# Decode attention on TensorE: cached scores and values laid by head into groups of 32 array columns

## The chip, the cores and the metric

The kernel runs as one program on the 8 cores of a Trainium2 chip, cores 0 to 3 on one die and 4 to 7 on the other. Each core has a matrix engine (TensorE, PE in the profile, with its weight loads as PEld), VectorE (DVE), ScalarE (ACT), GpSimd (POOL) and a queue that issues DMAs (SP). The metric is device time in microseconds (us) of the slowest core. The cores don't talk to each other, each computes its own share.

## What is computed

One layer of a hybrid encoder, for 2048 prompt frames and 32 decode frames. The part that matters here is differential attention of the decode frames over 4096 cached frames and their own 32. There are 4 heads; each has two maps (q1/k1 and q2/k2, 64 wide) and one value of 128:

```
s = einsum('bqhd,bkhd->bhqk', q, k) * (DIFF_DK ** -0.5)      # 8 maps
p = softmax(s).reshape(B, 4, 2, Lq, Lk)
a = p[:, :, 0] - lam * p[:, :, 1]
o = einsum('bhqk,bkhv->bqhv', a, v)
o = rms_normalize(o, 1e-5) * subln_w * (1 - lambda_init)
```

Prompt frames go through the same formula with a mask by blocks of 64. After that come an output projection, norms, a squared-ReLU MLP and the residuals.

## The kernel before

Each core owns 256 prompt frames and 4 decode frames (`OWN_DEC` = 4). The program has three stages: `projections` (0 to about 495 us), `attention` (to about 707) and `out_and_ffn`. All matmuls are in f32 or, split in a high and a low part, in fp32r. An f32 matmul shows as two records in the trace, an fp32r matmul and a transpose as one.

`attention` is written as one loop over steps `s` (78 of them). Every engine walks the same steps in its own program, and semaphores tie them together. The order on an engine is the order in the code.

Prompt part: step `s` (below 64) scores one block of up to 512 keys for one of 8 units (head, tile of 128 queries) and one of its two maps; maps alternate from step to step. `scores` (line 1274) issues three fp32r matmuls of 64 rows (rows 0 to 63 of the array for map 0, 64 to 127 for map 1) into one of three PSUM banks, `SB[s % 3]`. `maximum` on VectorE (L1122) takes the row maxima, `probs` on ScalarE (L1036) the exponentials, which frees the bank for step `s + 3`. Later steps scale map 2 on GpSimd (L1011), join the two maps on VectorE (L1160), turn the result by 128x128 transposes (L1284), copy it (L1045) and multiply with values (`times_v`, L1303, two records for each 128 keys). At a unit's end its output is normed (L1073, L1075, L1015, L1167 `mixd`) and turned (L1292). ScalarE and GpSimd also split the next head's keys (L1027, L1003).

Decode part, laid between the prompt steps:

- `qbd` (`dec_q`, L1179 and L1184) holds, for each head `j`, a 128x64 matrix of queries that is zero outside that head's columns: columns 0 to 31 are map 1 and 32 to 63 map 2, four of each per head. It is cleared and filled ahead of the loop.
- `dec_score(b, j)` (L1315) multiplies the cached keys of block `b` (512 keys) and head `j` with `qbd[:, j]`. The four heads of a block accumulate into the same 64 partitions of bank 6 or 7, in four steps one after another (`dec_score_at`). Block 0 runs ahead of the loop; blocks 1 to 8 begin at steps 0, 4, ... 28. Block 8 is the core's new 32 keys. After each block follow a maximum (L1203) and an exponential (L1067) over 64 partitions.
- Steps 33 to 35 compute the factors of all blocks; `dco` scales the probabilities (L1250).
- `dec_turn_probs` (L1330, L1326; steps 36 to 39 and 43 to 47) multiplies each 128 keys of the 64 rows with `pick`, a 64x16 matrix of ones that at once turns them and adds map 1 and map 2 of a row. `sgn` holds 1 for map 1 and minus lambda for map 2.
- `dec_with_v` (L1336, steps 41 to 73) multiplies the 16 turned rows (all heads) with all 512 value columns into 16 partitions of bank 6, 33 times. Of this 16x512 result only each head's own 4x128 part counts.
- Behind it ScalarE copies the 16x512 (L1098), TensorE turns it by four transposes (L1364), ScalarE squares and copies the heads' parts by eight small operations (L1105), and a sum over partitions (L1368), GpSimd's power (L1017) and one VectorE operation (L1255) write `mixT`. Then the third stage begins with L1469.

On SP the loads of a head's prompt keys (`k_raw`, L960), prompt values, cached keys (L262) and cached values (L970) stand in one fixed order; `load_vc(b)` waits until score block `b - 1` is complete (`d_s`).

Of the kernel before, what the change touches and what calls it, by code (L numbers as in the profile page):

```python
# [7 lines left out]
ALU = mybir.AluOpType  # L8
# [4 lines left out]
P = 128  # L13
# [125 lines left out]
def build_program():  # L139
# [22 lines left out]
    pick_d = given("pick", (2 * DEC, 16))  # L162
# [23 lines left out]
    pick = keep("pick", [P, HEADS * OWN_DEC])  # L186
# [83 lines left out]
def projections(nc, sch, g, at):  # L270
# [101 lines left out]
    with nc.Block() as block:  # L372
        @block.sync
        def _(sp):
# [22 lines left out]
            sp.dma_start(g["pick"][0:2 * DEC, :], g["pick_d"]).then_inc(s_const, 16)  # L397
# [436 lines left out]
def attention(nc, g, at):  # L834
# [11 lines left out]
    DB, R, A, KEYS, NCH = DEC_BLOCKS + 1, 2 * DEC, HEADS * OWN_DEC, PAST + DEC, PAST // P  # L846
# [20 lines left out]
    oall = place("dec_o", [A, N])  # L867
# [5 lines left out]
    qbd, pd = slot2("dec_q", [P, HEADS, R]), slot2("dec_probs", [R, KEYS])  # L873
# [17 lines left out]
    d_oc, d_ot, d_ss, d_mo, d_ro, d_mix = (sem(f"d_{n}") for n in ("all_o_copied", "o_turned", "sumsq", "meansq", "rstd", "normed"))  # L891
# [8 lines left out]
    dec_score_at = {s + j: (b, j) for b, s in enumerate(dec_start) if b for j in range(HEADS)}  # L900
# [50 lines left out]
    with nc.Block() as block:  # L951
# [68 lines left out]
        def _(act):  # L1020
# [37 lines left out]
            for s in range(STEPS):  # L1058
# [53 lines left out]
        def _(dve):  # L1112
# [80 lines left out]
            for s in range(STEPS):  # L1193
# [29 lines left out]
                if s == 6:  # L1223
# [4 lines left out]
                    steps(dve, nc.vector.memset(sgn[:], 1.0))  # L1228
                    steps(dve, nc.vector.tensor_copy(sgn[DEC:R, :], nlam[DEC:R, :]))
# [30 lines left out]
        def _(pe):  # L1260
# [46 lines left out]
            def dec_score(b, j):  # L1307
                if j == 0:
                    pe.wait_ge(d_q, 1)
                    if b < DEC_BLOCKS:  # L1310
                        pe.wait_ge(d_k[b], 16)
                    if b >= 2:
                        pe.wait_ge(d_exp, b - 1)
                keys = kc[b][:, j, :] if b < DEC_BLOCKS else kTd[:, j * DEC:(j + 1) * DEC]
                last = nc.tensor.matmul(DS[b % 2][0:R, 0:dwidth(b)], qbd[:, j, :], keys, start=(j == 0), stop=(j == HEADS - 1))  # L1315
                if j == HEADS - 1:
                    last.then_inc(d_s, 1)

            def dec_turn_probs(b):
# [4 lines left out]
                if b == DEC_BLOCKS:  # L1324
                    c = NCH * A // 2
                    nc.tensor.matmul(DT[0:DEC, c:c + A], pd[:, PAST:KEYS], pick[0:R, :], start=True, stop=True).then_inc(d_t, 1)  # L1326
# [7 lines left out]
            def dec_with_v(n, rows, v):  # L1334

                return nc.tensor.matmul(DO[0:A, :], adT[0:rows, n * A:(n + 1) * A], v, start=(n == 0), stop=(n == NCH))  # L1336

            for j in range(HEADS):
                dec_score(0, j)
            for s in range(STEPS):  # L1340
                if s < UNITS * SUB:
                    scores(s)
                if s in dec_score_at:
                    dec_score(*dec_score_at[s])
# [16 lines left out]
                if s == DEC_NEW + 2:  # L1361
                    pe.wait_ge(d_oc, 1)
                    for j in range(HEADS):
                        last = nc.tensor.transpose(DOT[:, j * A:(j + 1) * A], oall[:, j * HD:(j + 1) * HD], ident[0:A, 0:A])  # L1364
# [368 lines left out]
```

## Time and profile before

| what | us |
|---|---|
| median of 3 runs | 971.99 |
| the runs | 971.64 to 974.78 |
| profiled execution, slowest core (5) | 979.4 |
| shortest core in that execution (2) | 965.9 |
| TensorE busy | 902.6 (92%) |
| VectorE busy | 439.3 (45%) |
| ScalarE busy | 337.3 (34%) |
| GpSimd busy | 193.1 (20%) |

The profile is of one execution on its slowest core. Busy time of TensorE is a sum of modelled durations, longer than the distance between two starts; for the price of an instruction the starts are the better guide. The granted clock is a share of full speed, 1.00 for 2.4 GHz and 0.50 for 1.2 GHz. "x2" at the end of a row of the timeline means that two records of one kind which touch or overlap are merged into it. What stands in brackets is idle time before an instruction and what released it.

### The profile page before, as it was taken

Reading aid. Unit: us, or ns where it says so; the run is one execution under the profiler, and the core shown is the slowest. Engines: PE = TensorE matmul, PEld = TensorE weight load, DVE = VectorE, ACT = ScalarE, POOL = GpSimd, SP = SyncE. Lnnn points to the kernel's source line nnn. Section 1 sums busy time; section 2 is a strip of 40 time slices with the busy share of each in tenths; the row PEclk is TensorE's granted clock in tenths of the full one; section 3 lists DMA queues with packets and bytes.
Section 4 is the critical chain, followed back from the end, with each engine's and each line's share of the span. In section 5 each row is a group of like instructions: output and inputs, shape, how many; then the busy total and the mean of one; then the engine's idle time right before and its main releaser. Section 6 shows DMA issues by size and latency. Waiting matters only on the chain. (4 is left out here: it accounts for less than half of the span.)

```text
span 979.4 us, 14914 instructions; the slowest of 8 cores (965.9 to 979.4 us)
## 1 busy us (share of the span) xinstructions
PE 902.6 (92%) x4752; PEld 709.4 (72%) x4752; DVE 439.3 (45%) x737; ACT 337.3 (34%) x705; POOL 193.1 (20%) x211
## 2 busy tenths in 40 slices
PE   4899999999999999999979989998695999899994
PEld 3788888877888888777624557543394999899994
DVE  4744444434422222242356664445246677733312
ACT  4512222213321122034146553344364355533320
POOL 0222222230111111211103433123214222200000
PEclk9899999999999999999979995999797999988886
DMA  8522222027444444384046160602362355555401
GB/s 261 170 68 59 59 56 56 18 53 230 99 99 112 108 104 103 105 269 148 1 132 217 56 204 1 215 1 87 87 215 87 102 169 172 170 165 172 137 36 44
DMA packets 49752, 113.75 MB, mean 116 GB/s; under 512 B 6352, under 2 KB 28496, under 8 KB 46480
## 3 DMA queue, kind: packets, MB, share of 16 engines
q1 hardware_dynamic: 49680, 112.81, 39.2%
q8 instruction: 43, 0.70, 0.3%
q14 instruction: 29, 0.24, 0.1%
HBM read 101.64 MB, written 11.16 MB: 115 GB/s over the span
## 5 line engine op out<-in xcount | busy, mean ns | idle before, releaser
L745 PE MATMUL bank<-w_hi,rows_hi 128*128 128x512 f32 (+1 forms) x616 | 248.2, 403 | 11.2 <-DVE w_lo L240 11.2
L745 PE MATMUL bank<-w_hi,rows_lo 128*128 128x512 f32 (+1 forms) x616 | 243.2, 395 | 0.0
L745 PE MATMUL bank<-w_lo,rows_hi 128*128 128x512 f32 (+1 forms) x616 | 243.1, 395 | 0.0
L745 PEld LDWEIGHTS bank<-w_hi,rows_hi 128*128 128x128 f32 (+1 forms) x616 | 113.4, 184 | 39.5 <-issue 12.0
L745 PEld LDWEIGHTS bank<-w_hi,rows_lo 128*128 128x128 f32 (+1 forms) x616 | 113.0, 183 | 30.2
L745 PEld LDWEIGHTS bank<-w_lo,rows_hi 128*128 128x128 f32 (+1 forms) x616 | 113.5, 184 | 27.6
L1574 PE MATMUL bank<-cols_hi,w_hi 128*128 128x260 f32 x320 | 93.9, 294 | 15.3 <-DVE cols_lo L1520 6.5
L240 DVE SCALAR_TENSOR_TENSOR w_lo<-w_raw,gains,w_hi 128x512 fp32r<-128x512 f32 x120 | 84.0, 769 | 44.3 <-ACT w_hi L228 44.3
L483 POOL TENSOR_TENSOR rotated<-cos_term,sin_term 128x512 f32<-128x512 f32 (+1 forms) x40 | 52.1, 1301 | 237.0 <-DVE sin_term L648 237.0
L1574 PE MATMUL bank<-cols_lo,w_hi 128*128 128x260 f32 x320 | 92.3, 288 | 0.0
L1574 PE MATMUL bank<-cols_hi,w_lo 128*128 128x260 f32 x320 | 92.3, 288 | 0.0
L1611 PE MATMUL bank<-hidden_hi,w_hi 128*128 128x260 f32 x256 | 77.9, 304 | 6.1 <-PE bank L1611 3.3
L626 DVE TENSOR_TENSOR rows_lo<-x,rows_hi 128x1024 fp32r<-128x1024 f32 (+1 forms) x34 | 40.7, 1196 | 87.1 <-ACT rows_hi L531 87.1
L1036 ACT ACTIVATE probs<-bank,minus_maxima 128x512 f32<-128x512 f32 (+1 forms) x80 | 47.0, 590 | 89.9 <-DVE minus_maxima L1122 80.8
L1611 PE MATMUL bank<-hidden_lo,w_hi 128*128 128x260 f32 x256 | 77.2, 302 | 0.0
L1611 PE MATMUL bank<-hidden_hi,w_lo 128*128 128x260 f32 x256 | 77.2, 302 | 0.0
L228 ACT ACTIVATE w_hi<-w_raw,gains 128x512 fp32r<-128x512 f32 x120 | 75.5, 711 | 4.3 <-DMA w_raw<-wblk 4.3
L1574 PEld LDWEIGHTS bank<-cols_hi,w_hi 128*128 128x128 f32 x320 | 62.1, 194 | 18.1 <-issue 17.9
L237 DVE TENSOR_TENSOR w_lo<-w_raw,w_hi 128x1024 fp32r<-128x1024 f32 x40 | 47.4, 1240 | 61.3 <-ACT w_hi L228 61.3
L641 DVE SCALAR_TENSOR_TENSOR cos_term<-bank,rstd,rope 128x512 f32<-128x512 f32 (+1 forms) x40 | 30.0, 749 | 91.5 <-PE bank L745 91.4
L547 ACT ACTIVATE v<-bank,rstd_valid 128x512 f32<-128x512 f32 x30 | 20.7, 689 | 146.2 <-PE bank L745 145.9
L1122 DVE TENSOR_REDUCE minus_maxima<-bank 128x1 f32<-128x512 f32 (+1 forms) x64 | 43.1, 674 | 51.4 <-PE bank L1274 49.2
(179 smaller groups left out, 1326.0 us busy)
## 6 DMA issues: line engine op xcount, KB each, us to landing
w_raw<-wblk SPq DMA_DIRECT2D x100, 512.0 KB, 8.5
x<-xt SPq DMA_DIRECT2D x32, 512.0 KB, 6.4
cache_kT<-kct SPq DMA_DIRECT2D x8, 1024.0 KB, 13.3
cache_v<-vct SPq DMA_DIRECT2D x8, 1024.0 KB, 13.9
rope<-rope SPq DMA_DIRECT2D x34, 144.0 KB, 6.1
kt_scratch<-kT_out SPq DMA_DIRECT2D x16, 256.0 KB, 3.3
v_scratch<-v SPq DMA_DIRECT2D x16, 256.0 KB, 4.4
k_raw<-kt_scratch SPq DMA_DIRECT2D x4, 1024.0 KB, 6.7
```

The source lines that it names most:

```text
L228: last = nc.scalar.activation(w_hi[i][:, c], w_raw[i][:, c], ACT.Copy, scale=1.0 if gain is None else gain)
L237: last = nc.vector.tensor_tensor(out=w_lo[i][:, c], in0=w_raw[i][:, c], in1=w_hi[i][:, c].bitcast(F32), op=ALU.subtract)
L240: last = nc.vector.scalar_tensor_tensor(out=w_lo[i][:, c], in0=w_raw[i][:, c], scalar=gain, in1=w_hi[i][:, c].bitcast(F32), op0=ALU.mult, ...
L483: nc.gpsimd.tensor_tensor(out=rn[nr % 3][0:r, :], in0=t1[nr % 2][0:r, :], in1=t2[nr % 2][0:r, :], op=ALU.add).then_inc(s_rot, 1)
L547: nc.scalar.activation(v_out(n)[0:r, :], Z[n % 4][0:r, :], ACT.Copy, scale=rv[0:r, tile:tile + 1]).then_inc(s_pv, 1)
L626: nc.vector.tensor_tensor(out=rows_lo[v % 3][:, :, 0:r], in0=x[v % 3][:, :, 0:r], in1=rows_hi[v % 3][:, :, 0:r].bitcast(F32), op=ALU.subtr ...
L641: nc.vector.scalar_tensor_tensor(out=t1[nr % 2][0:r, :].rearrange("p (m d) -> p m d", d=d), in0=Z[n % 4][0:r, :].rearrange("p (m d) -> p m ...
L745: last = nc.tensor.matmul(Z[n % 4][0:r, :], l[:, k, 0:r], w[:, k * N:(k + 1) * N], start=(k == 0 and q == 0), stop=(k == KT - 1 and q == 2))
L1036: last = nc.scalar.activation(p[u % 2][:, c, b * N + c0:b * N + c1], SB[x % 3][:, c0:c1], ACT.Exp, bias=nm[u % 2][:, c, b:b + 1], accum_ou ...
L1122: nc.vector.tensor_reduce(out=nm[u % 2][:, c, b:b + 1], in_=SB[x % 3][:, 0:w], axis=AX.X, op=ALU.max, negate=True).then_inc(s_nm, 1)
L1574: last = nc.tensor.matmul(out[:, 0:COLS], w, r, start=(k == 0 and q == 0), stop=(k == KT - 1 and q == 2))
L1611: last = nc.tensor.matmul(PB[n % 4][:, 0:COLS], w, r, start=(k == 0 and q == 0), stop=(k == FT - 1 and q == 2))
```

## The change

- `qbd` becomes 128x32 for each head: 4 columns of map 1, 4 of map 2, 24 zero columns. `dec_score(b)` issues the four heads' matmuls in one step, each without accumulation, into partitions 32j to 32j + 31 of the bank. Maxima, exponentials and factors then run over 128 partitions, of which 8 in each 32 carry a row.
- `pick` becomes 128x16 with the ones where the rows now stand, and has two more columns from which `sgn` is made in one VectorE operation. The turning matmuls take 128 rows for 64.
- `dec_with_v` becomes four matmuls, one for each head: 4 stationary columns, 128 value columns, into partitions 32j to 32j + 3 and columns 0 to 127 of bank 6.
- `oall` becomes 128x128, is cleared once ahead of the loop, and filled by four copies of 4 partitions; one 128x128 transpose turns it, and two ScalarE operations (a strided square and a strided copy) take the place of eight.

```diff
-    dec_score_at = {s + j: (b, j) for b, s in enumerate(dec_start) if b for j in range(HEADS)}
+    dec_score_at = {s: b for b, s in enumerate(dec_start) if b}
@@ ScalarE
-                    nc.scalar.activation(oall[:], DO[0:A, :], ACT.Copy).then_inc(d_oc, 1)
+                    act.wait_ge(d_oz, 1)
+                    for j in range(HEADS):
+                        q = slice(j * G, j * G + OWN_DEC)
+                        last = nc.scalar.activation(oall[q, :], DO[q, 0:HD], ACT.Copy)
+                    last.then_inc(d_oc, 1)
...
-                        for j in range(HEADS):
-                            q = slice(j * OWN_DEC, (j + 1) * OWN_DEC)
-                            last = nc.scalar.activation(out[:, q], DOT[:, j * A + j * OWN_DEC:j * A + (j + 1) * OWN_DEC], func)
-                        last.then_inc(done, 1)
+                        nc.scalar.activation(out[:].rearrange("p (j q) -> p j q", j=HEADS),
+                                             DOT[:, 0:P].rearrange("p (j q) -> p j q", j=HEADS)[:, :, 0:OWN_DEC], func).then_inc(done, 1)
@@ VectorE
             steps(dve, nc.vector.memset(qbd[:], 0.0))
+            nc.vector.memset(oall[:], 0.0).then_inc(d_oz, 1)
...
-                    rows, col = slice(c * DK, (c + 1) * DK), c * DEC + j * OWN_DEC
+                    rows, col = slice(c * DK, (c + 1) * DK), c * OWN_DEC
...
-                    steps(dve, nc.vector.memset(sgn[:], 1.0))
-                    steps(dve, nc.vector.tensor_copy(sgn[DEC:R, :], nlam[DEC:R, :]))
+                    steps(dve, nc.vector.scalar_tensor_tensor(out=sgn[:], in0=pick[:, A + 1:A + 2], scalar=nlam[:],
+                                                              in1=pick[:, A:A + 1], op0=ALU.mult, op1=ALU.add))
@@ TensorE
-            def dec_score(b, j):
-                if j == 0:
...
-                last = nc.tensor.matmul(DS[b % 2][0:R, 0:dwidth(b)], qbd[:, j, :], keys, start=(j == 0), stop=(j == HEADS - 1))
-                if j == HEADS - 1:
-                    last.then_inc(d_s, 1)
+            def dec_score(b):
...
+                for j in range(HEADS):
+                    keys = kc[b][:, j, :] if b < DEC_BLOCKS else kTd[:, j * DEC:(j + 1) * DEC]
+                    last = nc.tensor.matmul(DS[b % 2][j * G:(j + 1) * G, 0:dwidth(b)], qbd[:, j, :], keys, start=True, stop=True)
+                last.then_inc(d_s, 1)
...
-                    last = nc.tensor.matmul(DT[:, c:c + A], pd[:, n * P:(n + 1) * P], pick[0:R, :], start=True, stop=True)
+                    last = nc.tensor.matmul(DT[:, c:c + A], pd[:, n * P:(n + 1) * P], pick[:, 0:A], start=True, stop=True)
...
-                return nc.tensor.matmul(DO[0:A, :], adT[0:rows, n * A:(n + 1) * A], v, start=(n == 0), stop=(n == NCH))
+                for j in range(HEADS):
+                    last = nc.tensor.matmul(DO[j * G:j * G + OWN_DEC, 0:HD], adT[0:rows, n * A + j * OWN_DEC:n * A + (j + 1) * OWN_DEC],
+                                            v[:, j * HD:(j + 1) * HD], start=(n == 0), stop=(n == NCH))
+                return last
...
-                    for j in range(HEADS):
-                        last = nc.tensor.transpose(DOT[:, j * A:(j + 1) * A], oall[:, j * HD:(j + 1) * HD], ident[0:A, 0:A])
-                    last.then_inc(d_ot, 1)
+                    nc.tensor.transpose(DOT[:, 0:P], oall[:], ident[:]).then_inc(d_ot, 1)
```

## Rows read from the trace of the kernel before

**Rows 1.** Spans and mean granted clocks of the cores.

```profile
core 5: 979.4 us, clock 0.930
```

**Rows 2.** Windows of core 5: busy us, instructions per engine; clock; DMA.

```profile
core 5: us, PE busy (x) PEld busy (x) DVE busy (x) ACT busy (x) POOL busy (x), PEclk, DMA share, GB/s
497.80:503.90 6.10, 6.07 (x8) 1.58 (x8) 3.51 (x6) 1.56 (x4) 0.00 (x0) 0.58 0.08 26
503.90:526.30 22.40, 22.40 (x62) 8.04 (x61) 14.18 (x37) 13.11 (x39) 5.88 (x5) 1.00 0.64 203
526.30:577.40 51.10, 50.52 (x225) 27.42 (x224) 30.02 (x63) 28.81 (x87) 19.59 (x18) 1.00 0.59 184
577.40:608.90 31.50, 27.92 (x119) 21.96 (x118) 15.32 (x43) 14.10 (x45) 10.24 (x9) 0.62 0.05 22
608.90:673.40 64.50, 64.27 (x283) 32.39 (x283) 31.35 (x74) 26.81 (x86) 14.56 (x15) 1.00 0.35 113
673.40:701.00 27.60, 22.67 (x88) 10.56 (x86) 10.77 (x14) 7.84 (x16) 7.10 (x5) 0.81 0.01 5
sum 203.20, PE 193.85 PEld 101.95 DVE 105.14 ACT 92.23 POOL 57.38; mean PE 32.31 PEld 16.99 DVE 17.52 ACT 15.37 POOL 9.56
```

**Rows 3.** Line 1274: instructions, ns min/median/max, first and last start.

```profile
L1274 PE MATMUL bank<-k_hi,q_hi x64: 393/493/792, 503.9 to 670.0; 64*128 64x512 f32 x56, 64*128 64x384 f32 x8
```

**Rows 4.** Waits of TensorE, 503 to 705: us in total, times, longest.

```profile
PE bank L1292 <- DVE mixd L1167: 5.5, 4, 2.9
PE bank L1284 <- DVE probs L1160: 3.4, 3, 2.3
```

**Rows 5.** Timeline of TensorE near 523: start us, us, line, shapes.

```profile
522.49 0.49 PE L1274 MATMUL bank<-k_hi,q_hi 64*128 64x512 f32 x1
...
523.38 1.07 PE L1315 MATMUL bank<-cache_kT,dec_q 128*64 128x512 f32 x2
...
524.38 0.49 PE L1274 MATMUL bank<-k_hi,q_hi 64*128 64x512 f32 x1
```

**Rows 6.** Timeline of TensorE near 582.

```profile
581.80 0.50 PE L1274 MATMUL bank<-k_hi,q_hi 64*128 64x512 f32 x2
582.14 0.40 PE L1274 MATMUL bank<-k_lo,q_hi 64*128 64x512 f32 x2
582.37 0.40 PE L1274 MATMUL bank<-k_hi,q_lo 64*128 64x512 f32 x2
```

**Rows 7.** Timeline of TensorE near 614.

```profile
613.62 0.50 PE L1274 MATMUL bank<-k_hi,q_hi 64*128 64x512 f32 x1
...
613.63 0.50 PE L1330 MATMUL bank<-pick,dec_probs 64*128 64x16 f32 x3
...
614.63 1.03 PE L1336 MATMUL bank<-cache_v,dec_probsT 128*16 128x512 f32 x2
```

**Rows 8.** Groups by form, TensorE, 497 to 705: busy us, mean ns.

```profile
L1315 PE MATMUL bank<-cache_kT,dec_q 128*64 128x512 f32 x64 | 36.2, 658 | 3.6 <-DVE dec_q L1184 3.6
```

**Rows 9.** Timeline of TensorE from 609.7; the last row begins a step.

```profile
609.72 1.03 PE L1336 MATMUL bank<-cache_v,dec_probsT 128*16 128x512 f32 x2
610.69 1.16 PE L1303 MATMUL bank<-v_head,probsT 128*128 128x128 f32 x8
611.77 0.50 PE L1274 MATMUL bank<-k_hi,q_hi 64*128 64x512 f32 x1
```

**Rows 10.** Timeline ahead of the loop.

```profile
497.83 6.17 PE L1315 MATMUL bank<-cache_kT,dec_q 128*64 128x512 f32 x8 [3.60 <-DVE dec_q L1184]
...
498.22 1.28 DVE L1189 TENSOR_TENSOR q_lo<-diff_qT,q_hi 128x512 fp32r<-128x512 f32 x2
```

**Rows 11.** Timeline behind the loop.

```profile
701.51 0.57 ACT L1098 ACTIVATE dec_o<-bank 16x512 f32<-16x512 f32 x1
...
704.02 2.91 POOL L1017 TENSOR_TENSOR dec_rstd<-dec_meansq,minus_half 128x16 f32<-128x16 f32 x1 [1.72 <-ACT dec_meansq L1109]
```

**Rows 12.** Cached keys issued at 502.2 and 502.7: time to landing.

```profile
DMA to landing us min/median/max: 13.1/14.2/15.3
```

More of the change, by code:

```diff
@@ L161, in build_program @@
     ident_d = given("ident", (P, P))
-    pick_d = given("pick", (2 * DEC, 16))
+    pick_d = given("pick", (P, HEADS * OWN_DEC + 2))
     lam_d = given("lam", (1, 4 * DK))
@@ L185, in build_program @@
     subw = keep("subw", [P, HD])
-    pick = keep("pick", [P, HEADS * OWN_DEC])
+    pick = keep("pick", [P, HEADS * OWN_DEC + 2])
     nlam = keep("minus_lambda", [P, 1])
@@ L396, in _ @@
             load_rope(1)
-            sp.dma_start(g["pick"][0:2 * DEC, :], g["pick_d"]).then_inc(s_const, 16)
+            sp.dma_start(g["pick"][:], g["pick_d"]).then_inc(s_const, 16)
             sp.dma_start(g["subw"][:], g["subln_d"].to_broadcast([P, HD])).then_inc(s_const, 16)
@@ L866, in attention @@
     dtop, dlt, dr, sgn = (place(f"dec_{n}", [R, 1]) for n in ("top", "row_sum", "row_factor", "sign"))
-    oall = place("dec_o", [A, N])
+    oall = place("dec_o", [P, HD])
     od, osq, dmo, dro = (place(f"dec_{n}", [P, A]) for n in ("oT", "oT_squares", "meansq", "rstd"))
@@ L872, in attention @@
     slot2 = Place(nc, g["slot_at"] + 2 * g["SLOT_BYTES"])
-    qbd, pd = slot2("dec_q", [P, HEADS, R]), slot2("dec_probs", [R, KEYS])
+    qbd, pd = slot2("dec_q", [P, HEADS, G]), slot2("dec_probs", [R, KEYS])
     adT = slot2("dec_probsT", [P, (NCH + 1) * A])
@@ L890, in attention @@
     d_t, d_ev, d_av, d_od, d_sq = (sem(f"d_{n}") for n in ("turned", "turned_copied", "times_v", "o_copied", "squares"))
[L891 removed]
+    d_oz, d_oc, d_ot, d_ss, d_mo, d_ro, d_mix = (sem(f"d_{n}") for n in ("all_o_cleared", "all_o_copied", "o_turned", "sumsq", "meansq", "rstd", "normed"))
     BELOW, SUMS, RECIPROCAL, FACTORS = range(SUB, SUB + 4)
@@ L1305, in times_v @@
                 last.then_inc(s_av, 1)
-            def dec_score(b, j):
-                if j == 0:
[L1309 to L1314, printed above, removed]
-                last = nc.tensor.matmul(DS[b % 2][0:R, 0:dwidth(b)], qbd[:, j, :], keys, start=(j == 0), stop=(j == HEADS - 1))
-                if j == HEADS - 1:
-                    last.then_inc(d_s, 1)
+            def dec_score(b):
+                pe.wait_ge(d_q, 1)
+                if b < DEC_BLOCKS:
+                    pe.wait_ge(d_k[b], 16)
+                if b >= 2:
+                    pe.wait_ge(d_exp, b - 1)
+                for j in range(HEADS):
+                    keys = kc[b][:, j, :] if b < DEC_BLOCKS else kTd[:, j * DEC:(j + 1) * DEC]
+                    last = nc.tensor.matmul(DS[b % 2][j * G:(j + 1) * G, 0:dwidth(b)], qbd[:, j, :], keys, start=True, stop=True)
+                last.then_inc(d_s, 1)
             def dec_turn_probs(b):
@@ L1325, in dec_turn_probs @@
                     c = NCH * A // 2
-                    nc.tensor.matmul(DT[0:DEC, c:c + A], pd[:, PAST:KEYS], pick[0:R, :], start=True, stop=True).then_inc(d_t, 1)
+                    nc.tensor.matmul(DT[0:DEC, c:c + A], pd[:, PAST:KEYS], pick[:, 0:A], start=True, stop=True).then_inc(d_t, 1)
                     return
@@ L1697 @@
     ident = np.eye(P, dtype=np.float32)
-    pick = np.zeros((2 * DEC, HEADS * OWN_DEC), np.float32)
-    for i in range(HEADS * OWN_DEC):
-        pick[i, i] = pick[DEC + i, i] = 1.0
+    pick = np.zeros((HEADS, P // HEADS, HEADS * OWN_DEC + 2), np.float32)
+    for j in range(HEADS):
+        for q in range(OWN_DEC):
+            pick[j, q, j * OWN_DEC + q] = pick[j, OWN_DEC + q, j * OWN_DEC + q] = 1.0
+    pick[:, :, -2] = 1.0
+    pick[:, OWN_DEC:2 * OWN_DEC, -2:] = (0.0, 1.0)
+    pick = pick.reshape(P, -1)
     lam = np.concatenate([np.asarray(v) for v in (lambda_q1, lambda_k1, lambda_q2, lambda_k2)], axis=1)
```

7 lines of the change are left out of this document (3 added, 4 removed).

## The prediction

> **What bounds the kernel now.** I began with the spans and clocks of the cores: the profiled execution is 979.4 us on its slowest core, core 5 [rows 1], and the median of the three runs is 971.99 us. The change touches one stage only, the attention, so next I cut that stage with the table of windows [rows 2]. Its six stretches are the first decode score block (497.8 to 503.9), steps 0 to 11 of the step loop (to 526.3), steps 12 to 31 (to 577.4), steps 32 to 40 (to 608.9), steps 41 to 63 (to 673.4), and steps 64 to the end (to 701.0). TensorE (PE) is busy 193.9 of 203.2 us, while VectorE is busy 105.1 and ScalarE 92.2: the stage runs at TensorE's pace. The steps can be counted because line 1274 issues one prompt score per step, 64 of them, from 503.9 to 670.0 [rows 3]. The waits of TensorE agree: inside the loop it waits 5.5 us for `mixd` and 3.4 us for `probs`, and hardly for anything else [rows 4]. So a microsecond taken off TensorE in the loop counts until ScalarE's and VectorE's chains come late. These are the next bound.
>
> What one step costs is read from starts, not from modelled durations. In a step that has nothing but its prompt score and one decode score, the prompt score starts at 522.49, the decode score at 523.38, the next step at 524.38 [rows 5]: 1.89 us, of which 0.89 is the prompt score and 1.00 the decode score. A decode score is two records of 0.50 us, each sweeping 512 columns.
>
> The row on which the forecast hangs is this [rows 6]. At 581.80 two matmuls of line 1274 start in one merged row (x2), then two at 582.14, two at 582.37. These are the prompt scores of steps 34 and 35. They lie on rows 0 to 63 and 64 to 127 of the array, and both took the time of one. The order in the queue is three of step 34, then three of step 35, so the second score did not wait for the first. A second case: at 613.62 a prompt score on the upper rows starts, and at 613.63 the turning matmuls of line 1330, on the lower rows [rows 7]. Matmuls on disjoint parts of the array thus run together here, single-pass (fp32r) and two-record (f32) ones alike. No row shows this for parts that are disjoint in columns.
>
> **The change, part by part.**
>
> 1. Decode scores (line 1315). Before, one matmul of 64 columns in each of four steps, accumulating; after, four matmuls of 32 columns in one step, each in its own partitions. There are 64 records over the cached keys, 36.2 us by duration [rows 8]. If the four run together as in [rows 6], a block costs two slots of 0.50 plus small offsets. I take 1.15 us instead of 4.0. The price is bounded by 1.0 (full overlap) and 4.0 (none).
>    The prompt scores' mode changes also get fewer. The first record after a change comes 0.34 us after its predecessor (581.80 to 582.14), otherwise 0.23 (582.14 to 582.37) [rows 6]. Three of four steps lose one such pair, about 0.2 us.
>
> 2. Values (line 1336). Before, 512 columns in two records: 609.72 to 610.69, 0.97 us. After, eight records of 128 columns. The nearest row is line 1303: eight records of 128 columns from 610.69 to 611.77, 0.135 us each [rows 9]. Together: 2 x 0.135, offsets, and the mode change: I take 0.47, a saving of 0.5 for each of 33 groups. Serial: 8 x 0.135 + 0.1 = 1.18, a loss of 0.2 each.
>    The Trainium skill ("TensorEngine Tiling (Array Packing)", Instruction Overhead) puts about 60 cycles on each matmul and advises against taking the tiling factor from a dimension that is already small. As an estimate from that page, six more records at 60 cycles are 0.15 us a group, 5 us in all where nothing overlaps. This is near the serial price above, and would be hidden in the other case.
>
> 3. Turning matmuls (line 1330). They go from 64 rows to all 128. In one step they lay wholly beside a prompt score [rows 7]. This cover is lost: their eight records then cost up to the 1.0 us between 613.63 and 614.63. I take +1.0 (bounds 0 and 2).
>
> 4. Ahead of the loop and behind it. `dec_q` has half the bytes to clear and the new clearing of `dec_o` is of that half's size, so the wait for `dec_q` (3.60 us [rows 10]) stays. The larger `pick` load is early and small. The sign becomes one VectorE operation for two. At the end one ScalarE copy of 0.57 us becomes four of 4 partitions (no row; bounds 0.57 and 1.1), four transposes become one, eight small ScalarE operations become two. All of it lies between 701.5 and the POOL power at 704.0, which with its 2.91 us is untouched [rows 11]. It is on the path; I take 0, bounds -0.6 and +0.6. SP's queue gains no instruction, and its cached-value loads wait for score blocks that now end earlier. The key load of a block lands 13.1 to 15.3 us after issue [rows 12]. The block first used at step 12 is issued at 502.2, so it lands between 515.3 and 517.5, and step 12 can't score it sooner.
>
> Now the sum, with what comes late next:
> - 497.8 to 526.3. Block 0 runs at the half clock: eight records took 6.1 us, two slots 1.7. The first prompt score needs `q_lo`, which VectorE has by 499.5 [rows 10], so it can start at about 499.6. Blocks 1 to 3 save 3 x 2.85 = 8.6, mode changes 2.4, together with block 0 15 us. But VectorE was busy 14.2 us and ScalarE 13.1 in steps 0 to 11 [rows 2]; starting at 501 with about 0.2 us of handing over per step they need until about 517.5, when the keys are there too. I take 8.5.
> - 526.3 to 577.4. 16 decode scores at 1.1 (with mode change) become four blocks of 1.15: 17.6 - 4.6 = 13. That leaves 38 us of TensorE over 30.0 of VectorE, so TensorE still leads. Each of some three heads' ends will wait more for `mixd` and `probs`: 4 us. I take 9.
> - 577.4 to 608.9. Nothing is removed. 0.
> - 608.9 to 673.4. 23 value groups x 0.5 = 11.5; 3 back in waits, 1 for part 3. I take 7.5.
> - 673.4 to 701.0. Ten groups x 0.5 = 5, but TensorE is idle 4.9 us here [rows 2] in waits for VectorE and POOL. I take 3.
> Sum 28 us. The granted clock takes some back: it was 0.62 in 577.4 to 608.9 although TensorE was busy 27.9 of 31.5 us [rows 2], with waits just before. More waits make more such stretches. A further 8 us at half clock costs 4. Net 24 us: 979.4 - 24 = 955.4 for the profiled execution. The same 2.45% off the median gives 948.
>
> **Rivals.**
> *The queue holds heads back in order.* The two records of one head use the same columns, so if no matmul may pass another, the next head's first record starts with this head's second. Eight slots become five. A block costs 2.5 and a value group 5 x 0.135 + 0.1 = 0.78. By stretch, less what comes late, that gives 7 + 5 + 4 + 1.5 = 17.5 less 1.5 for the clock, 16 us: 956. The Trainium skill states this order ("TensorE: Matmul & The Clock Gate", Part 3, The mechanism): matmuls start and end in program order. Against it stand [rows 6], where the second step's first matmul started with the first step's first. Chance 0.12.
> *Column groups take turns (slower).* Row halves read different partitions. Column groups would read four streams from the same partitions, and no row shows that. Then the scores save only mode changes, 3 us; 33 value groups cost 0.21 more each, 7; part 3 costs 1. Net +5: 977. It turns to a loss once a short record costs over 0.12 us (0.97 / 8). The change would then not do what it says. Chance 0.15.
> *The clock takes the gain.* Tiles overlap, but with shorter sweeps the clock is at its half level (1.2 of 2.4 GHz) in the turning steps 43 to 47 and in the thin steps of 12 to 31, some 28 us more, each costing half. 24 - 14 = 10: 962. For it speaks the 0.62 of steps 32 to 40; against it that the clock was 1.00 in both stretches before [rows 2]. Chance 0.12.
>
> **How the numbers follow.** Forecast 0.58, in order 0.12, turns 0.15, clock 0.12, something unforeseen 0.03. 0.3% is about 2.9 us and about what a measurement of this kernel tells from no change. Faster: 0.58 + 0.12 + 0.10 = 0.80. Slower: 0.12 of the turns case. Same: 0.08, the rest of it and of the others. Range: without new waits or clock loss the sum is 11 (VectorE's 14.2 us from 501) + 13 + 11.5 + 5 = 40.5, so 931. Upwards it takes in both faster rivals and ends short of the turns case at 971. Outside lie 0.15 for turns and 0.05.
>
> **What would show it.** After, the four score matmuls of a block should start within 0.1 us of each other and the next record of another kind about 1.1 us later; 2.5 means in order, 4.0 means turns. A value group should last about 0.45 us, not 0.8 or 1.2. Step 12 should begin near 517, and step 32 near 560 instead of 577.4. Waits for `mixd` and `probs` should grow from 8.9 to some 15 us. The clock table should show whether steps 12 to 31 and 41 to 47 stay at 1.00. The prediction is wrong if column groups take turns, or if ScalarE and VectorE hand over more slowly than 0.2 us a step.

## The result and the profile after

The kernel with the change takes 976.54 us (median of 6 runs, 975.52 to 992.22), the kernel before, run beside it, 972.52. The ratio is 1.0035, 95% interval 1.002 to 1.005: slightly slower, where 948.0 was forecast in a range of 931 to 971. Medians here are over all executions, while ratios and their intervals leave out the executions in which the cores of a die ran at a lower granted clock than the others and took longer.

The profiled execution of after, spans and mean granted clocks of two cores:

```profile
core 2: 973.2 us, clock 0.904
core 5: 973.9 us, clock 0.898
```

That these spans lie below the 979.4 us of [rows 1] says nothing of the attention: in its third stage core 5 of before has a stretch at a granted clock of 0.81 (861 to 967 us) that after doesn't have; core 2 of before is without it and has 965.9 us. So the comparison is made inside the attention, on core 5, by stretches of steps as in [rows 2]. The starts of the prompt scores set the bounds. The table of windows of after (us, busy us of PE, PEld, DVE, ACT, POOL with their instructions, granted clock, DMA share, GB/s):

```profile
core 5: us, PE busy (x) PEld busy (x) DVE busy (x) ACT busy (x) POOL busy (x), PEclk, DMA share, GB/s
498.60:521.90 23.30, 20.71 (x65) 9.36 (x61) 15.86 (x37) 12.16 (x37) 5.09 (x4) 0.50 0.57 181
521.90:576.50 54.60, 48.09 (x223) 32.12 (x223) 30.26 (x66) 28.86 (x87) 19.79 (x18) 0.74 0.59 191
576.50:608.20 31.70, 27.97 (x118) 22.72 (x117) 15.02 (x44) 14.23 (x46) 9.80 (x9) 0.62 0.01 4
608.20:681.70 73.50, 71.08 (x413) 45.95 (x413) 31.20 (x72) 26.08 (x84) 14.56 (x15) 0.66 0.32 101
681.70:706.00 24.30, 16.35 (x154) 11.67 (x153) 11.12 (x16) 8.67 (x19) 7.11 (x5) 0.76 0.01 2
```

| part | before, us (clock) | after, us (clock) | forecast | measured |
|---|---|---|---|---|
| start of step 12 | 526.3 (1.00) | 521.9 (0.50) | -8.5 | -4.4 |
| steps 12 to 31 | 51.1 (1.00) | 54.6 (0.74) | -9 | +3.5 |
| steps 32 to 40 | 31.5 (0.62) | 31.7 (0.62) | 0 | +0.2 |
| steps 41 to 63 | 64.5 (1.00) | 73.5 (0.66) | -7.5 | +9.0 |
| step 64 to the copies of the decode output (701.51, 706.35) | 28.1 | 24.65 | -3 | -3.45 |

The clock of the first line is that of steps 0 to 11. These steps themselves took 23.3 us for 22.4; step 12 begins sooner because block 0 is short and began 1.1 us earlier.

The sum is +4.85 us, and the copies do start 4.84 us later. Three stretches that ran wholly at 1.00 now run at 0.50, 0.74 and 0.66. A clock of c over a length L is 2 x (1 - c) x L at the lower of the two levels (1.2 of 2.4 GHz): 23.3 + 28.4 + 50.0 = 102 us more, where the forecast charged 8 us.

The work itself became as short as forecast. The timeline of TensorE in after, where the clock is full:

```profile
541.99 1.06 PE L1319 MATMUL bank<-cache_kT,dec_q 128*32 128x512 f32 x8
...
609.11 0.40 PE L1340 MATMUL bank<-cache_v,dec_probsT 128*4 128x128 f32 x8
609.45 1.16 PE L1306 MATMUL bank<-v_head,probsT 128*128 128x128 f32 x8
...
612.64 1.07 PE L1333 MATMUL bank<-pick,dec_probs 128*128 128x16 f32 x8
613.64 0.40 PE L1340 MATMUL bank<-cache_v,dec_probsT 128*4 128x128 f32 x8
```

Eight records of the four heads (x8) end 1.06 us after the first began, where [rows 5] had two records in 1.07 and three more steps of the same. A value group starts 0.34 us ahead of the next line's work, where [rows 9] had 0.97. The eight turning records take 1.00 us, now uncovered. Over the whole stage, by form:

```profile
L1340 PE MATMUL bank<-cache_v,dec_probsT 128*4 128x128 f32 x256 | 16.0, 334 | 0.0
L1319 PE MATMUL bank<-cache_kT,dec_q 128*32 128x512 f32 x64 | 12.9, 889 | 3.5 <-DVE dec_q L1187 3.5
```

The cached scores have 12.9 us of busy time for the 36.2 of [rows 8], half clock included. What the same rows look like at the lower clock, ahead of the loop and in steps 0 to 3:

```profile
496.73 1.94 PE L1319 MATMUL bank<-cache_kT,dec_q 128*32 128x512 f32 x8 [3.49 <-DVE dec_q L1187]
498.60 0.79 PE L1277 MATMUL bank<-k_hi,q_hi 64*128 64x512 f32 x1
...
500.17 1.93 PE L1319 MATMUL bank<-cache_kT,dec_q 128*32 128x512 f32 x8
```

A block takes 1.87 us (496.73 to 498.60), a prompt score 1.57 (498.60 to 500.17). Before, block 0 was eight records in one unbroken row of 6.17 us [rows 10], and the clock was 1.00 behind it [rows 2].

The waits of TensorE in after, 497 to 712:

```profile
PE bank L1295 <- DVE mixd L1169: 13.2, 6, 3.3
PE bank L1287 <- DVE probs L1162: 5.2, 3, 2.6
```

`mixd` and `probs` together are 18.4 us for the 8.9 of [rows 4]. The 15 forecast was near. So the waits don't explain the missing 33 us; the clock is the suspect. Behind the loop, from the first copy (706.35) to the power (709.11) it is 2.76 us, before 2.51: +0.25, inside the bounds of 0.6.

### The profile page after: what moved, and what is told of

It reads as the page before. It is cut to its first block and busy times, and to the rows that moved or that the text cites. A ratio compares the mean times of both kernels' runs of the same rounds, so it can differ in the third digit from the quotient of the medians.

```text
span 973.9 us, 15301 instructions; the slowest of 8 cores (972.9 to 973.9 us)
## 1 busy us (share of the span) xinstructions
PE 885.1 (91%) x4947; PEld 720.3 (74%) x4947; DVE 439.1 (45%) x737; ACT 336.5 (35%) x702; POOL 192.1 (20%) x211
## 5 line engine op out<-in xcount | busy, mean ns | idle before, releaser
L1614 PE MATMUL bank<-hidden_hi,w_hi 128*128 128x260 f32 x256 | 72.9, 285 | 5.9 <-PE bank L1614 3.3
L1614 PE MATMUL bank<-hidden_hi,w_lo 128*128 128x260 f32 x256 | 72.4, 283 | 0.0
L1614 PE MATMUL bank<-hidden_lo,w_hi 128*128 128x260 f32 x256 | 72.1, 282 | 0.0
L620 DVE TENSOR_REDUCE sumsq<-x_squares 128x128 f32<-128x1024 f32 (+1 forms) x17 | 32.4, 1905 | 72.8 <-ACT x_squares L519 72.7
```

The lines of the kernel that those rows point to most:

```text
L620: nc.vector.tensor_reduce(out=ssum[v % 2][:, 0:r], in_=sq[:, :, 0:r].rearrange("p k n -> p n k"), axis=AX.X, op=ALU.add).then_inc(s_ssum, 1)
L1614: last = nc.tensor.matmul(PB[n % 4][:, 0:COLS], w, r, start=(k == 0 and q == 0), stop=(k == FT - 1 and q == 2))
```

## The experiments

Ratios are to the kernel before, run beside each one. Lines of the code are those of the changed kernel. "Full" and "half" are the two levels of the clock, 2.4 and 1.2 GHz. A "unit" is one head and one tile of 128 queries. Each expectation has theories of its own under its letters.

**Which half of the change.** The scores' part alone (values, copies and output turning as before):

```diff
-                for j in range(HEADS):
-                    last = nc.tensor.matmul(DO[j * G:j * G + OWN_DEC, 0:HD], adT[0:rows, n * A + j * OWN_DEC:n * A + (j + 1) * OWN_DEC],
-                                            v[:, j * HD:(j + 1) * HD], start=(n == 0), stop=(n == NCH))
-                return last
+                return nc.tensor.matmul(DO[0:A, :], adT[0:rows, n * A:(n + 1) * A], v, start=(n == 0), stop=(n == NCH))
```

This is the product with values, against the changed kernel.

> The change's score part alone (four heads' scores in one step, 32 columns each; 128-row turning); the product with values stays 16x512 as before. Theory A (the granted clock takes the gain): the new kernel reached step 41 at 608.2 us against 608.9 before, having begun the scores 1.1 us earlier; so the score part alone saves TensorE about 25 us and gives all of it back in a half-level clock from 492 to 533 and after the waits for mixd at steps 20 and 28. Total 972 to 973 us, within 0.3% of before; steps 41 to 63 at full clock again and 64 to 66 us long. Theory B (the rearranged order costs by itself, the clock is incidental): slower than before by the whole 3 to 4 us, 976.

971.46 us, ratio 0.9995 (0.9973 to 1.0017). And the values' part alone on the scores of before (four steps, 64 columns):

> The change's value part alone: four matmuls of 4x128 in own partitions for each 128 keys, its copies and transpose; decode scores and turning as before. Theory A: until step 40 as before (clock 1.00 from 503 to 583); from step 41 each group takes 0.34 us for 0.97, TensorE gets ahead of ScalarE and VectorE, waits for mixd at steps 44, 52 and 60 and falls to the half clock after each wait: steps 41 to 63 take 70 to 74 us for 64.5, total 976 to 980. Theory B (the value part is a gain, the loss comes from the scores): 955 to 960.

989.98 us (median of 4; the two that enter the ratio took 979.60 and 980.16), ratio 1.0088 (1.0059 to 1.0117). The windows of the first, core 2, then of the second, core 5:

```profile
498.00:521.90 23.90, 21.58 (x68) 9.28 (x60) 16.57 (x38) 12.58 (x38) 5.10 (x4) 0.50 0.53 177
521.90:576.50 54.60, 47.83 (x221) 32.02 (x222) 30.18 (x68) 28.89 (x88) 19.83 (x18) 0.74 0.59 193
...
608.20:673.00 64.80, 64.78 (x283) 32.85 (x283) 31.56 (x74) 27.06 (x87) 14.63 (x15) 1.00 0.35 114
```

```profile
526.30:577.40 51.10, 50.14 (x234) 28.50 (x232) 29.03 (x68) 28.92 (x89) 15.92 (x14) 1.00 0.57 172
...
608.90:682.00 73.10, 70.45 (x401) 45.61 (x402) 30.90 (x73) 25.99 (x84) 14.55 (x15) 0.64 0.31 101
```

Each part lowers the clock in its own steps and nowhere else: the scores in steps 0 to 31 (0.50 and 0.74), the values in steps 41 to 63 (0.64). The first breaks even, the second costs more than it saves. The two ratios don't add up to the 1.0035 of both parts; that of the values rests on two executions.

**Is it the added wait?** Each unit's `turn_out` and its copy on ScalarE a step later, ahead of the turning of probabilities, so that `mixd` is there:

```diff
-                if (w := unit(s, OUT)) is not None:
-                    turn_out(w)
+                if (w := unit(s, OUT + 1)) is not None:
+                    turn_out(w)
```

> The new kernel, with the turning of a unit's output (and ScalarE's copy of it) one step later on TensorE, ahead of that step's turning of probabilities: TensorE has one more prompt score to do before it needs mixd. Nothing is left out. Theory A (a wait at each unit's end drops the clock): the waits for mixd shrink from 13.2 us to under 6, the half-level stretches after steps 44, 52 and 60 vanish, steps 41 to 63 take 50 to 58 us for 73.5, and the total falls to 955 to 962. Theory C (too little work in the array for the full clock, waits or not): the half-level stretches stay and the total stays within 3 us of 976.5. Theory B: no change.

974.62 us, ratio 1.002 (1.000 to 1.004). The waits of core 2 in 497 to 712, then its windows:

```profile
PE bank L1287 <- DVE probs L1162: 12.0, 6, 3.3
PE bank L1295 <- DVE mixd L1169: 4.6, 3, 3.0
```

```profile
608.00:640.00 32.00, 32.00 (x184) 22.32 (x182) 11.16 (x29) 10.31 (x33) 4.79 (x5) 0.63 0.51 165
640.00:680.00 40.00, 33.68 (x286) 21.36 (x278) 21.42 (x52) 20.23 (x60) 11.30 (x12) 0.91 0.15 54
```

The wait for `mixd` fell as expected, from 13.4 us on core 2 of after to 4.6, but that for `probs` grew from 6.1 to 12.0: the edit moved the waits more than it removed them. Behind 640 the half stretches shrink. And from 608 to 640 TensorE shows no idle time at all (32.00 busy of 32.00), while the granted clock is 0.63. So the clock can be low without a wait beside it; how much the waits contribute, this run doesn't settle.

**Does it need a gap at all?** The 32-column scores, one head in each of four steps, as the scores stood before:

```diff
-    dec_score_at = {s: b for b, s in enumerate(dec_start) if b}
+    dec_score_at = {s + j: (b, j) for b, s in enumerate(dec_start) if b for j in range(HEADS)}
```

> The new kernel with the decode scores again one head a step in four steps, each still 32 columns wide into its own partitions. Nothing overlaps among the four, so TensorE is as busy in time as before, with half the columns of a score. Theory A in the form 'time without gaps keeps the clock': steps 0 to 31 as before, clock 1.00 from 503 to 583, step 41 at 608 to 609; the loss of the value part stays, total 976 to 980. Theory C (columns in use count): the clock stays at half in steps 0 to 12 although TensorE is never idle, and step 41 comes after 615.

997.87 us, ratio 1.0281 (1.0253 to 1.0310). Windows of core 2, steps 0 to 11, then to the transposes of steps 13 and 14, then on:

```profile
497.07:537.47 40.40, 40.40 (x65) 12.07 (x61) 14.66 (x39) 13.99 (x40) 8.71 (x8) 0.50 0.56 194
537.47:545.30 7.83, 7.83 (x15) 2.72 (x14) 3.30 (x5) 2.23 (x6) 0.17 (x1) 0.51 0.66 204
545.30:560.00 14.70, 14.70 (x68) 7.96 (x68) 6.36 (x18) 6.50 (x20) 0.00 (x0) 1.00 0.01 2
```

TensorE is busy for 48 us without a gap, and the clock stays at half; twelve steps take 40.4 us for the 22.4 of [rows 2]. This looked like a question of columns: 64 before, 32 now. The Trainium skill ("TensorE: Matmul & The Clock Gate", Loop structure matters more than you think) says that back-to-back matmuls keep the engine warm and that waits let it go cold. These 48 us of back-to-back work didn't raise the clock. Whether such work keeps a full clock is another question, and the runs with spread heads behind fillers, further down, agree with the Trainium skill there: 22.0 us at 1.00. That waits let the clock fall fits `fill_pre`, below: full until a wait of 0.95 us ahead of 504.96, half from 506 on.

**Fillers.** The next runs add f32 matmuls into a bank that is overwritten or idle. They compute nothing that is used:

```diff
+            def filler(out, n, rows=qdT[0]):
+                for _ in range(n):
+                    nc.tensor.matmul(out[:], ident[:], rows[:], start=True, stop=True)
```

One in each of the 64 steps, `filler(SB[x % 3], 1)` ahead of the scores:

> The new kernel plus one matmul without use (f32, 128x128 by 512 columns, 1.0 us at full clock) in each of the 64 score steps, into that step's own score bank ahead of its scores. Theory C (the granted clock follows how much of the array is in use, and it takes the gain): the clock is 1.00 from about 505 us on through steps 1 to 31 and again in 41 to 63, and 64 us of added work cost little: total 975 to 990. If the clock were only incidental: 1030 or more.

1009.0 us in one execution (cores 986.7 to 1007.5), above the 975 to 990 of theory C. Windows of core 4, then the fillers' group of that core by form:

```profile
500.00:600.00 100.00, 98.95 (x402) 47.53 (x401) 52.50 (x125) 48.84 (x147) 28.77 (x27) 0.96 0.45 148
600.00:620.00 20.00, 20.00 (x67) 14.15 (x66) 5.20 (x11) 5.62 (x16) 5.20 (x5) 0.50 0.00 1
620.00:700.00 80.00, 78.39 (x529) 43.17 (x529) 33.25 (x84) 31.00 (x97) 14.68 (x16) 1.00 0.27 93
```

```profile
L1266 PE MATMUL bank<-diff_qT,ident 128*128 128x512 f32 x128 | 74.1, 663 | 0.0
```

74.1 us of added work lengthen core 4, the shortest, by 13.5 us (986.7 for 973.2 in after), and the longest, core 0, by 34.6: the clock and waits that TensorE had anyway pay for the rest. The stretch of 600 to 620, turning steps, stays at half although TensorE is never idle there and a filler stands in every step. Three fillers ahead of the loop only:

```diff
+            pe.wait_ge(d_k[0], 16)
+            filler(SB[0], 3, kc[0][:, 0, :])
             dec_score(0)
```

> The new kernel plus three such matmuls ahead of the first decode score, where TensorE waits 3.5 us for dec_q. Theory C with a memory (raising the clock takes a lot of array in use, holding it takes less): the clock is back at 1.00 by about 502 and holds through steps 0 to 19, which were at half level until 533; step 13 begins near 518 to 520 for 525.3, total 969 to 972. Without such a memory the clock falls again within some us and the total is 976 to 979.

977.53 us, ratio 1.0024 (0.9991 to 1.0058). The clock is full from about 499 on, and is lost again near 506. Windows of core 2, then its wait (us in total, times, longest) in 500 to 522:

```profile
500.28:507.70 7.42, 6.47 (x37) 2.32 (x33) 4.81 (x11) 4.49 (x13) 0.00 (x0) 0.88 0.86 308
...
513.30:520.60 7.30, 4.83 (x12) 2.45 (x10) 6.25 (x18) 3.85 (x13) 2.31 (x2) 0.50 0.36 82
```

```profile
PE bank L1281 <- ACT probs L1036: 4.7, 4, 1.6
```

At full clock TensorE now outruns ScalarE: it waits for `probs`, which frees the score bank, four times and 4.7 us, and the clock falls. The sum had allowed "about 0.2 us of handing over per step" for this, 2.4 us in twelve steps. So the short block 0 does cost the clock its early rise, but giving that rise back alone gains nothing: 977.53 us for the 976.54 of after.

**A version with both.** `late_out`, the three ahead, four at step 36 into idle bank 6, and two ahead of the scores of steps 29, 37, 45, 53 and 61:

```diff
+                if x % SUB == (OUT + 1) % SUB and x > SUB + OUT:
+                    filler(SB[x % 3], 2)
...
+                if s == DEC_TURN:
+                    pe.wait_ge(d_exp, DB)
+                    filler(DO, 4)
```

> late_out with the three matmuls ahead of the loop, four at step 36 (where TensorE waits for the factors and for mixd) and two ahead of the scores of steps 29, 37, 45, 53 and 61. Theory C: the half-level stretches 491 to 531, 583 to 607 and 614 to 638 shrink to under 12 us each; 17 us of added work return 25 to 35: total 950 to 962. If filling cannot hold the clock in the turning steps 37 to 40 and 43 to 48: 965 to 975.

962.19 us (median of 5; the four that enter the ratio took 953.38 to 964.45), ratio 0.9812 (0.9760 to 0.9865), six cores at 947.7 to 950.6 in the profile. Against it the kernel before with four fillers at step 36, and the kernel before with all of these edits but the three ahead:

> The kernel before plus four such matmuls at step 36 alone, in place of an idle stretch of 3 us. Theory C: the clock does not fall at 585, or is back by 600, and 24 us at half level become under 12: total 962 to 968 for 972 to 974. If the turning and transposing steps 37 to 40 pull the clock down by themselves: 973 to 976.

> The kernel before with late_fill's other edits (turning of the output a step later, four added matmuls at step 36, two ahead of the scores of steps 29, 37, 45, 53, 61), without the three ahead of the loop, as its clock is full from 503 on anyway. It asks whether late_fill gains by the clock alone. If the layout in column groups is worth its overlap once the clock is held: this one gains only at the stretch 585 to 609, up to 10 us, and pays 14 us of added work, total 970 to 980, so clearly behind late_fill. If the treatment of the clock alone gives the gain: 953 to 960.

977.16 us, ratio 1.0016 (0.9972 to 1.0060), and 973.03 us, ratio 0.9986 (0.9945 to 1.0028). The first only shortened the half stretch of steps 32 to 40, in the second it is gone on seven of eight cores. Steps 0 to 11, 12 to 31, 32 to 40 and 41 to 63 of the version with both, core 0, and nearly the same stretches of the kernel before with the same edits:

```profile
497.54:517.88 20.34, 15.64 (x65) 7.10 (x61) 14.19 (x35) 12.12 (x37) 5.10 (x4) 0.72 0.68 218
517.88:571.28 53.40, 47.56 (x227) 30.76 (x227) 30.96 (x66) 29.03 (x87) 19.93 (x18) 0.79 0.55 183
571.28:595.60 24.32, 23.57 (x131) 16.23 (x130) 16.27 (x42) 13.39 (x42) 10.39 (x9) 1.00 0.07 22
595.60:656.90 61.30, 59.46 (x443) 36.76 (x442) 33.96 (x77) 27.84 (x91) 14.57 (x15) 0.94 0.37 121
```

```profile
500.00:578.00 78.00, 77.59 (x305) 38.06 (x304) 45.53 (x107) 44.49 (x133) 24.95 (x22) 1.00 0.60 183
578.00:608.00 30.00, 29.44 (x155) 19.01 (x156) 20.11 (x51) 14.80 (x45) 12.99 (x13) 1.00 0.16 57
608.00:680.00 72.00, 67.85 (x279) 32.39 (x277) 30.10 (x71) 28.11 (x85) 16.14 (x16) 1.00 0.28 80
```

Steps 32 to 40 take 24.3 us for 31.7, and steps 41 to 63 take 61.3 for 73.5, with six of the fillers in each. On the kernel before, the same edits gain nothing that can be measured, though it is at 1.00 throughout. So with the clock held in steps 32 to 63 the layout is worth 15.6 us between these two core 0's (963.3 to 947.7), and 16.8 between the medians of all cores (966.2 to 949.4). 8.7 us of the first lie between the starts of steps 41 and 63 (66.5 to 57.8 us). Steps 12 to 31 aren't shorter, 53.4 us at 0.79 for the 52.3 of the kernel before with the same edits.

Six more fillers, in steps 1, 3, ... 11:

> late_fill with one more added matmul ahead of the scores of steps 1, 3, 5, 7, 9 and 11 each. Late_fill had the full clock from 496 but lost it again at 503 to 506 and 510 to 534. Theory C: the clock now holds through steps 0 to 13, 6 us of work return about 10: ratio to before 0.974 to 0.978, half-level time between 500 and 540 under 10 us. If the early steps are bound by ScalarE and VectorE: 0.981 to 0.984.

957.86 us (median of 4), ratio 0.9814 (0.9743 to 0.9886): no more than without them. Its window of 500 to 520 on core 3 has a clock of 0.96 for 0.76, the one of 520 to 575 has 0.80 for 0.78. Even so its steps 0 to 11 take 20.9 us there (499.13 to 520.01), where the forecast had about 18, so the clock isn't all that these steps lack.

**Columns or unbroken work?** The same version with fillers of 32 columns:

```diff
-                    nc.tensor.matmul(out[:], ident[:], rows[:], start=True, stop=True)
+                    nc.tensor.matmul(out[0:G, :], ident[:, 0:G], rows[:], start=True, stop=True)
```

> late_fill with the same 17 added matmuls, as long in time, but 32 of 128 columns wide (the first 32 columns of the identity, 32 output partitions). Theory C (the clock follows how much of the array is in use, not whether TensorE is busy): the half-level stretches of the new kernel return (about 583 to 607 and 614 to 638) and the total is 970 to 985. If filling the gaps in time is what holds the clock (theory A), the result is that of late_fill, ratio to before 0.98.

965.48 us, ratio 0.9871 (0.9826 to 0.9916). On core 0 the clock is 0.99 in 575 to 606 and 0.94 in 606 to 668, about as with the wide ones (1.00 in their steps 32 to 40, 0.94 in 41 to 63). The theory of columns was wrong for holding the clock in these steps. Ahead of the loop alone:

> The changed kernel with three added f32 matmuls ahead of the step loop, as in the run with fillers ahead of it, but each on 32 columns of the array for 128 (their result is never read). With the wide ones the granted clock of all cores rose to 1.00 at 497 to 499 us and fell again near 507. Theory A (raising the clock from its half level needs columns in use): it now stays at half from 492 until the turning steps, near 525 or later, as in the changed kernel without fillers, and the ratio is 1.000 to 1.010. Theory B (time filled without a gap is enough): the clock rises at about 497 to 500 as with the wide ones; ratio within 0.003 of that run's 1.002.

978.57 us, ratio 1.0023 (0.9979 to 1.0066), which is the wide ones' 1.0024. Timeline, then windows, of core 5:

```profile
494.05 4.44 PE L1266 MATMUL bank<-cache_kT,ident 128*32 128x512 f32 x5 [0.74 <-PEq L372]
497.44 1.07 PE L1323 MATMUL bank<-cache_kT,dec_q 128*32 128x512 f32 x3
```

```profile
492.00:499.00 7.00, 6.07 (x21) 2.08 (x22) 5.16 (x20) 4.97 (x9) 0.00 (x0) 0.51 0.07 21
499.00:506.00 7.00, 6.05 (x33) 2.35 (x32) 4.83 (x9) 3.56 (x10) 0.00 (x0) 0.98 0.46 154
```

The clock rises at 499, behind 5 us of f32 matmuls that use 32 columns. Theory A fell here too. What, then, held `spread_heads` at half? Its one-head steps behind wide and behind narrow fillers:

> The changed kernel's 32-column layout with one head in each of four steps, as in the earlier run with heads spread over the steps (ratio 1.028, half clock 491 to 545, after which the clock held 1.00 in score-only steps), and three added f32 matmuls on all 128 columns ahead of the loop. Theory A (32-column heads can hold a full clock once it is raised, but can't raise it): the clock rises near 497 and steps 1 to 11 take 1.9 us each for 3.4, so step 12 begins near 525 and the ratio falls by about 0.02, to 1.000 to 1.012. Theory B (the 32-column heads let the clock fall whatever its level): it is back at half within 15 us, step 12 begins later than 535 and the ratio stays above 1.018.

> As the run with spread heads behind three wide fillers (full clock from 497 to 565 us, step 12 at 522.4 on core 2), but the three fillers ahead of the loop use 32 columns of the array. Theory A (columns in use count somewhere): with nothing wider than 32 columns but the prompt scores' halves, the clock stays or comes back to half before step 12, which begins later than 530. Theory C (columns don't count; an unbroken stretch of f32 matmuls raises the clock, and the steps then hold it): the clock rises at 495 to 500 and step 12 begins at 517 to 523 on every core.

986.63 us, ratio 1.0099 (1.0049 to 1.0149), and 979.87 us in one execution. What is left of the first ratio is near the 1.0088 of the values' part alone. Windows of core 2 of the first (the second row is steps 0 to 11) and of core 0 of the second, where these steps run from 497.91 to 519.94:

```profile
493.50:500.30 6.80, 6.06 (x15) 2.00 (x14) 5.83 (x19) 4.70 (x8) 0.00 (x0) 0.60 0.07 22
500.33:522.36 22.03, 22.03 (x65) 7.37 (x61) 14.54 (x37) 13.08 (x39) 5.75 (x5) 1.00 0.64 206
```

```profile
500.00:519.90 19.90, 19.90 (x55) 6.53 (x54) 13.26 (x35) 12.83 (x38) 5.70 (x5) 1.00 0.71 243
```

The very steps that stayed at half for 40.4 us hold the full clock, in 22.0 us, once something else has raised it, and fillers of 32 columns are enough for that. The last question is whether it is the place. Three narrow fillers ahead of the scores of step 4 only:

```diff
+                if x == 4:
+                    filler(SB[x % 3], 3)
```

> The changed kernel's layout with one head in each of four steps, and nothing ahead of the loop (there the clock stayed at half from 491 to 545 us without a gap on TensorE), with three added f32 matmuls of 32 columns ahead of the prompt scores of step 4, at about 511 us. Theory C (an unbroken stretch of f32 matmuls raises the clock, wherever it stands): it rises to 1.00 at 511 to 518 and stays there, some 28 us earlier, so that step 12 begins 8 to 14 us earlier than without them less the 5 us that the three take. Theory D (only filling the wait for dec_q ahead of the loop matters): the clock stays at half until about 545 or later.

986.53 us in one execution. Timeline, then windows, of core 0:

```profile
512.31 4.38 PE L1266 MATMUL bank<-diff_qT,ident 128*32 128x512 f32 x5
516.62 0.50 PE L1283 MATMUL bank<-k_hi,q_hi 64*128 64x512 f32 x1
```

```profile
509.88:516.60 6.72, 6.72 (x12) 1.72 (x11) 0.69 (x1) 0.78 (x2) 0.00 (x0) 0.51 0.76 321
516.60:531.25 14.65, 14.65 (x42) 4.93 (x41) 10.92 (x31) 9.29 (x29) 5.79 (x5) 1.00 0.10 30
```

The clock rises at 516 and stays, on all eight cores, at 509 to 516. Step 12 begins at 531.25 for 537.47. Neither the width of the fillers nor the filled wait decides: an unbroken run of some 5 us of f32 matmuls was followed by the full clock ahead of the loop and at step 4, and steps in which one f32 head alternates with a 64-row prompt score hold the clock but didn't raise it. Block 0 was such a run before (6.1 us) and isn't one in after (1.87 us).

A run of that length isn't necessary, though. In `spread_heads` the clock rises at 545, right behind one head's score and four transposes on 128 rows (542.46 to 545.31); in after, core 5, it rises near 533 behind 2.8 us of transposes and value matmuls (529.46 to 532.21). And all fillers are both f32 and 128 rows deep, while the prompt scores are fp32r and use 64 rows: no run separates these two.

## Why the prediction was wrong

- *What bounds the kernel.* Right: TensorE sets the pace, and ScalarE's and VectorE's chains came next.
- *Part 1, decode scores.* Right: 1.06 us for the forecast 1.15, from 4.0. The row on disjoint rows, [rows 6], did carry over to disjoint columns.
- *Part 2, values.* Right: 0.34 us for 0.47, a saving of 0.63 us a group for 0.5. The six further records add at most 0.07 us to the 0.27 of two records by [rows 9]. The 0.15 us a group estimated from the Trainium skill ("TensorEngine Tiling (Array Packing)", Instruction Overhead) for the case without overlap isn't paid here, where the groups overlap.
- *Part 3, turning matmuls.* Right: 1.00 us, without cover.
- *Part 4, head and tail.* Right within its bounds: +0.25 us behind the loop, and the wait for `dec_q` is 3.5 us. But the head did more than the sum allowed: the short block 0 no longer raised the clock.
- *Waits.* 18.4 us for "some 15", near. But this is at the lower clock. At full clock the 0.2 us a step for handing over in steps 0 to 11 was too little: TensorE waited 4.7 us for `probs` there in `fill_pre`, where 2.4 was allowed. The prediction had named this as a sign of being wrong.
- *The sum.* Its failed step is "A further 8 us at half clock costs 4": it was some 102 us. By the forecast's own rate these would cost 51; what the sum missed is 33 us, 37 with the 4 already in it, so a microsecond at half clock cost less than half of one. The forecast priced half clock only as a thing that follows waits, from the 0.62 of steps 32 to 40. It had read that block 0 of before ran at half and the loop behind it at 1.00 [rows 2], and didn't ask what had raised the clock: the very work that part 1 takes away. That is only a part of it, as `fill_pre` gave the early rise back and gained nothing; the shorter values lower the clock of their own steps without it (0.64 with the values' part alone), and at full clock TensorE then waits for `probs` and loses the clock again. The three stretches at a lower clock missed by 4.1, 12.5 and 16.5 us; the two in which the clock is near that of before (steps 32 to 40, and 64 to the end) came within 0.5 us. A small slip without effect: by its own rule of three steps in four, the 2.4 us for mode changes in steps 0 to 11 should be 1.8; the 8.5 taken there comes from the other engines.
- *Rivals.* In order: out, a block would take 2.5 us. The rule of the Trainium skill ("TensorE: Matmul & The Clock Gate", Part 3, The mechanism) that matmuls start in program order doesn't hold back other heads here: four heads' two records each share 1.06 us. Turns: out. The clock takes the gain: this is what happened. Its stretches (steps 12 to 31, the turning steps) were about right, its 28 us far too small. Its cause, short sweeps, fits the turning steps, where the values' part alone gives 0.64; for steps 0 to 11 it doesn't, as each score still sweeps 512 columns there. Its total of 962 us was a gain, which didn't come. It had a chance of 0.12.
- *What would show it.* Step 12 at 521.9 for 517, step 32 at 576.5 for 560.

How much the clock took is shown by the runs in which it is held: there steps 41 to 63 take 61.3 us with six fillers in them, where the forecast had 57.0 (64.5 - 7.5). Steps 12 to 31 never reached their forecast of 42.1: 53.4 us at a clock of 0.79 in the best version. What they would take at 1.00 without fillers wasn't tried.

Open stays why a step of one f32 head and one prompt score holds the full clock but didn't raise it in 40 us, and why the turning steps with no idle time (32.00 of 32.00 us in `late_out`) are at 0.63 with eight short value records and at 1.00 with two long ones. Fillers together with the later output turn bring the turning steps back to 0.94; what the difference in the engine is, no run here shows.

## What to carry to other kernels

Matmuls on disjoint groups of 32 columns run together at next to no cost (four heads in 1.06 us for 4.0), so packing takes off TensorE what it promises. But look at what the removed work did for the clock: where the granted clock rises in the profile, name the run of matmuls just ahead of it, and if the change shortens that run, price the stretch behind it at half clock. Where the change makes TensorE outrun the engines that free its banks, do the same behind each new wait. A few useless matmuls in a known wait, ahead of the loop and at the places where a wait or thin work begins, can be worth more than they cost: here seventeen of them and a later output turn took most cores from 973 to about 949 us, where those of the kernel before have about 968. On the kernel before the same edits, but for the three ahead of the loop, gained nothing.

## What the hardware did that was not expected

- A gap-free TensorE can stay at 1.2 GHz: 48 us in `spread_heads`, busy 40.40 of 40.40 us in steps 0 to 11.
- The same steps have two speeds with nothing in them changed: 40.4 us, or 22.0 us behind three fillers of 32 columns. For these steps the level at which they are entered decides; in others (`fill_pre`, behind 506) the full clock was lost again.
- The width of the fillers made no measurable difference: those of 32 and of 128 columns gave 1.0023 and 1.0024 ahead of the loop, 0.9871 and 0.9812 in the full version (intervals overlap).
- The cores of an execution can be alike: in the profiled one of after the mean clocks of the eight cores lie between 0.898 and 0.904.
